# Another order of weight chunks, first products and attention fillers in a fused two-block transformer kernel

**Trace summary.** How to read it: one execution, slowest core, us unless ns; L and a number is a source line. 1 busy time by engine, 2 the same in 40 slices (tenths; PEclk the granted TensorE clock), 3 DMA queues, 4 the chain that set the end, 5 groups by cost and what they waited for, 6 DMA issues and landing times.

```text
span 2527.0 us, 40836 instructions
## 1 busy us (share of the span) xinstructions
PE 2470.1 (98%) x16888; PEld 2082.1 (82%) x16888; DVE 1314.4 (52%) x2034; ACT 997.9 (39%) x1520; POOL 50.9 (2%) x72
## 2 busy tenths in 40 slices
PE   8999999999999999999999999999999999998999
PEld 7998899998978888876457888887888887867999
DVE  5468775488763333345674443343433333365654
ACT  5346545366462222252374321224321225356432
POOL 0000000000000000000030000000000000021000
PEclk9999999999999999999999999999999999999999
DMA  6546546454442322234724222224232232543553
GB/s 250 181 148 247 181 167 207 161 184 151 151 170 81 124 84 90 101 117 156 286 98 150 96 97 100 89 103 151 95 113 85 89 119 89 189 157 131 177 185 108
DMA packets 66422, 357.61 MB, mean 142 GB/s; under 512 B 15440, under 2 KB 20688, under 8 KB 30032
## 3 DMA queue, kind: packets, MB, share of 16 engines
q1 hardware_dynamic: 66256, 355.25, 39.8%
HBM read 350.80 MB, written 1.05 MB: 139 GB/s over the span
## 4 chain that ended last, share of the span: by engine, by line
PE 92%; DVE 3%; DMA 2%; ACT 2%; issue 1%; POOL 0%; SPq 0%; DVEq 0%; ACTq 0%; POOLq 0%
PE psum L1341 16%; PE psum L1342 16%; PE psum L1343 16%; PE psum L836 11%; PE psum L873 7%; PE psum L875 7%; PE psum L874 7%; PE psum L953 1%; PE psum L959 1%; PE psum L954 1%; PE psum L1226 1%; DMA wring<-in_w_mod 1%; PE psum L984 1%; PE psum L986 1%; PE psum L985 1%; PE psum L1374 1%
## 5 line engine op out<-in xcount | busy, mean ns | idle before, releaser
L1925 ACT ACTIVATE w_hi<-wring 128x1024 fp32r<-128x1024 f32 (+1 forms) x240 | 273.3, 1143 | 524.1 <-PE psum L1343 517.7
L2545 DVE TENSOR_TENSOR w_lo<-wring,w_hi 128x1024 fp32r<-128x1024 f32 (+1 forms) x240 | 318.6, 1330 | 299.0 <-ACT w_hi L1925 298.7
L1341 PE MATMUL psum<-h_hi,w_hi 128*128 128x512 f32 (+1 forms) x1280 | 464.4, 363 | 0.0
L1342 PE MATMUL psum<-h_lo,w_hi 128*128 128x512 f32 (+1 forms) x1280 | 464.0, 363 | 0.0
L1343 PE MATMUL psum<-h_hi,w_lo 128*128 128x512 f32 (+1 forms) x1280 | 464.0, 363 | 0.0
L873 PE MATMUL psum<-h_hi,w_hi 128*128 128x256 f32 (+1 forms) x1176 | 354.0, 301 | 2.6 <-ACT slab L1864 1.2
L875 PE MATMUL psum<-h_hi,ring_lo 128*128 128x256 f32 (+1 forms) x1176 | 349.2, 297 | 0.0
L874 PE MATMUL psum<-h_lo,w_hi 128*128 128x256 f32 (+1 forms) x1176 | 348.5, 296 | 0.0
L2397 DVE TENSOR_TENSOR ring_lo<-wring,w_hi 128x1024 fp32r<-128x1024 f32 x208 | 247.1, 1223 | 163.2 <-ACT w_hi L1801 161.2
L1341 PEld LDWEIGHTS psum<-h_hi,w_hi 128*128 128x128 f32 x1280 | 241.6, 189 | 37.4
L1342 PEld LDWEIGHTS psum<-h_lo,w_hi 128*128 128x128 f32 x1280 | 241.7, 189 | 37.3
(11 more groups left out here) (216 smaller groups left out, 3534.3 us busy)
## 6 DMA issues: line engine op xcount, KB each, us to landing
wring<-in_w_b_ffn_in SPq DMA_DIRECT2D x80, 1024.0 KB, 4.9
wring<-in_w_mod SPq DMA_DIRECT2D x72, 1024.0 KB, 5.0
wring<-in_w_b_ffn_out SPq DMA_DIRECT2D x64, 704.0 KB, 4.0
wring<-in_w_b_merge SPq DMA_DIRECT2D x24, 1024.0 KB, 4.9
wring<-in_w_b_out SPq DMA_DIRECT2D x16, 1024.0 KB, 4.8
wring<-in_w_b_in SPq DMA_DIRECT2D x16, 1024.0 KB, 5.1
wring<-in_w_b_q SPq DMA_DIRECT2D x12, 1024.0 KB, 5.0
wring<-in_w_b_k SPq DMA_DIRECT2D x12, 1024.0 KB, 4.8
```

The source lines that it names most:

```text
L1341: nc.tensor.matmul(acc, wh[:, k, :], rhs_hi[k], start=(k == 0), stop=False)
L1342: nc.tensor.matmul(acc, wh[:, k, :], rhs_lo[k], start=False, stop=False)
L1925: A(part_piece(w_hi, q, i), raw_piece(c, i), ACT.Copy).then_inc(weights_rounded, 1)
L2545: V.tensor_tensor(part_piece(w_lo, q, i), raw_piece(c, i), part_piece(w_hi, q, i).bitcast(F32), ALU.subtract).then_inc(weights_split, 1)
```

**Old kernel.**

| | before |
|---|---|
| median of three executions | 2529.41 us (2528.78 to 2529.68) |
| the profiled execution, its own time | 2528.78 us |
| its span in the profile | 2527.0 us |
| TensorE products busy | 2470.1 us (98%) |
| TensorE weight loads busy | 2082.1 us (82%) |
| VectorE busy | 1314.4 us (52%) |
| ScalarE busy | 997.9 us (39%) |
| mean granted TensorE clock | 0.994 |

**Task.**

```python
def trunk_layer(xl, xc, c, c_ctx, prm, even, ctx_out, ropes):
    mod_l = adaln(c[:, None, :], prm)          # silu(cond) @ mod_w + mod_b, nine parts
    mod_c = adaln(c_ctx[None, None, :], prm)
    def half_ffn(x, m, name):
        sh, sc, g = m
        h = modulate(rms_norm_2(x, prm[name + "_norm"]), sh, sc)
        return x + 0.5 * g * swiglu(h, prm[name + "_w_in"], prm[name + "_w_out"])
    xl = half_ffn(xl, mod_l[0:3], "ffn1")
    xc = half_ffn(xc, mod_c[0:3], "ffn1")
    hl = modulate(rms_norm_2(xl, prm["mix_norm"]), mod_l[3], mod_l[4])
    hc = modulate(rms_norm_2(xc, prm["mix_norm"]), mod_c[3], mod_c[4])
    mixer = even_mixer if even else odd_mixer   # starts with hl @ prm["w_in"], hc @ prm["w_in"]
    ol, oc = mixer(hl, hc, prm, ctx_out, ropes)
    xl = xl + mod_l[5] * ol
    xl = half_ffn(xl, mod_l[6:9], "ffn2")
    ...
```

**Modification.** Four things are changed, and none alters what is computed. The order of the first products: the third feature tile (k = 2) of the first two output tiles comes behind all of the third output tile's first two feature tiles, with both of its parts together. The mixer's chunks: two `in` chunks stand in the ring ahead of the third and fourth modulation chunks, where before one stood behind the third; `hold` and `norm_mods` follow this. The half chunks of modulation: none behind the last spread of the mixer's norm, and the late ones in two places. The fillers: the tanh, the gates and the weight splits ("part") of the two attentions of the second block come in earlier steps, and in the second one a rope comes ahead of a weight split.

```diff
--- before.py
+++ after.py
@@ -89,16 +89,11 @@
 def first_passes(N):
 
     order = FIRST_SHORT if N == SEQ else FIRST
-    head, second, third, rest = order[0:4], order[4:6], order[6:8], order[8:]
-
-    def whole(groups):
-        return [(k, i, part) for k, i in groups for part in range(2)]
-
-    return ([(k, i, 0) for k, i in head] + [(k, i, 1) for k, i in head] + [(k, i, 0) for k, i in third] + whole(second)
-            + [(k, i, 1) for k, i in third] + whole(rest))
-
-
-CHAIN = {"b2.0.n1": (1, 0, 2, 0, 3), "b1.1": (1, 0, 1, 0, 2), "b2.1.n2": (1, 0, 1, 0, 2), "b2.0.nm": (1, 1, 1, 1, 1), "b2.1.nm": (1, 1, 1, 1, 1)}
+    head = order[0:4]
+    return [(k, i, 0) for k, i in head] + [(k, i, 1) for k, i in head] + [(k, i, part) for k, i in order[4:] for part in range(2)]
+
+
+CHAIN = {"b2.0.n1": (1, 0, 2, 0, 3), "b1.1": (1, 0, 1, 0, 2), "b2.1.n2": (1, 0, 1, 0, 2), "b2.0.nm": (1, 1, 1, 1, 0), "b2.1.nm": (1, 1, 1, 1, 0)}
 SECOND_AT = {"b2.1.n1": 3, "b2.1.n2": 1}
 ROUND_AT = {"b1.0": (KD, KD), "b2.0.n1": (0, 0), "b1.1": (KD - 2, KD - 2), "b2.1.n2": (KD - 2, KD - 2)}
 
@@ -120,17 +115,17 @@
     elif nm == "b2.0.att":
         for at, kind in ((0, "mean"), (1, "center"), (2, "square"), (3, "var"), (4, "invert"), (5, "scale")):
             out[at].append((kind, 0, 0))
-        for i, at in enumerate((6, 7, 8, 9)):
+        for i, at in enumerate((6, 6, 7, 8)):
             out[at].append(("tanh", 0, i))
-        for i, at in enumerate((7, 8, 9, 10)):
+        for i, at in enumerate((7, 7, 8, 9)):
             out[at].append(("gate", 0, i))
-        for piece, at in enumerate((5, 6, 12, 13)):
+        for piece, at in enumerate((5, 6, 7, 8)):
             out[at].append(("part", 0, piece))
     if nm.startswith("b1"):
         for c in range(1, 14):
             out[c].append(("split", l, c))
     if nm == "b2.1.att":
-        for piece, at in enumerate((6, 7, 16, 17)):
+        for piece, at in enumerate((4, 5, 7, 8)):
             out[at].append(("part", 1, piece))
     return out
 
@@ -174,9 +169,9 @@
     for l in range(2):
         ffn(f"b2.{l}.ffn1", f"b2.{l}.n1")
         between = [(f"mod{m}", 1, KD * 256) for m, _ in MODS[f"b2.{l}.nm"]]
-        plan += between[0:3] + [(f"b2.{l}.in", 1, KD * 256)] + between[3:]
+        plan += between[0:2] + [(f"b2.{l}.in", 2, KD * 256)] + between[2:]
         if l == 0:
-            plan += [("b2.0.in", 4, KD * 256)]
+            plan += [("b2.0.in", 3, KD * 256)]
             taps = [(f"mod{m}", 1, KD * 256) for m, _ in MODS["b2.0.conv"]]
             plan += taps[0:2] + [("b2.0.taps", 1, len(PE_CONV) * QUADS * P)]
             plan += [("b2.0.in", 2, KD * 256)] + taps[2:]
@@ -186,7 +181,7 @@
             mods("b2.0.heads")
         else:
             between = [(f"mod{m}", 1, KD * 256) for m, _ in MODS["b2.1.heads"]]
-            plan += [("b2.1.in", 7, KD * 256)] + between[0:3] + [("b2.1.in", 1, KD * 256)] + between[3:]
+            plan += [("b2.1.in", 6, KD * 256)] + between[0:3] + [("b2.1.in", 1, KD * 256)] + between[3:]
         fill(f"b2.{l}.att")
         plan += [(f"b2.{l}.out", 4, KD * 256)]
         ffn(f"b2.{l}.ffn2", f"b2.{l}.n2")
@@ -883,7 +878,9 @@
                 per = BANK // N
                 accs, chunks = {}, {}
                 for k, i, part in first_passes(N):
-                    if (k, i, part) == (2, 0, 0):
+                    if part == 0 and k == 0 and i == 2:
+                        late_mods(4)
+                    if part == 0 and k == 2 and i == 0:
                         late_mods(6)
                     if k == 0 and part == 0:
                         if i % 2 == 0:
@@ -1083,23 +1080,21 @@
 
             def hold(nm):
 
-                state["held"] = []
                 state["todo"] = [(m, a) for m in MODS.get(nm, []) for a in range(2)]
                 if nm == "b1.1":
                     state["held"] = [state["c"] + 1, state["c"] + 2]
                 if nm in ("b2.0.nm", "b2.1.nm"):
-                    state["held"] = [state["c"] + 3]
+                    state["held"] = [state["c"] + 2, state["c"] + 3]
                 if nm.replace(".n", ".ffn") in FFNS:
                     state["c"] += 1
                     state["held"] = [state["c"] + SECOND_AT.get(nm, len(MODS[nm]))]
-                state["skipped"] = list(state["held"])
 
             def norm_mods(n):
 
                 for (l, m), a in state["todo"][0:n]:
                     modulation(l, m, bank=state["rows_bank"], some=(a,))
-                    while a and state["c"] in state["skipped"]:
-                        state["c"] += 1
+                    if a and state["c"] in state["held"]:
+                        state["c"] += len(state["held"])
                 del state["todo"][0:n]
 
             def late_mods(at):
@@ -1361,8 +1356,10 @@
                 def first_pieces():
 
                     for k, i, part in first_passes(N):
-                        if (k, i, part) in ((2, 0, 0), (2, 2, 0)):
-                            late_mods(4 if i == 0 else 6)
+                        if part == 0 and k == 0 and i == 2:
+                            late_mods(4)
+                        if part == 0 and k == 2 and i == 0:
+                            late_mods(6)
                         if k == 0 and part == 0:
                             vacated(i)
                             pe.wait_ge(weights_split, piece_number(nm, 0, i) + 1)
@@ -2909,8 +2906,8 @@
             for i in range(len(head_norms("b2.1.heads")[1])):
                 scale_pieces("b2.1.heads", i)
                 if i == 4:
+                    rope_pieces("b2.1.heads")
                     split_chunk(projections[8])
-                    rope_pieces("b2.1.heads")
             attention("b2.1.att")
             add_mixer("b2.1", 1, 1, 2)
             add_mod_bias(1, 24, 32)
```

**Estimate beforehand.** TensorE was taken to bound the kernel, busy 2470 of 2527 us, so only its waits could change. The terms 7.4 + 1.0 - 1.0 gave +7.4 us, 2536.8 us; predicted 2536.5 us, between 2531 and 2541.

**After the run.** The kernel now needs 1.4% more time.

| | before | after |
|---|---|---|
| median of four executions | 2529.55 us (2528.78 to 2530.79) | 2565.11 us (2561.31 to 2568.67) |
| ratio | | 1.014, 95% interval 1.0122 to 1.0157 |
| span in the profile | 2527.0 us | 2562.5 us |
| TensorE products busy | 2470.1 us | 2481.9 us |
| mean granted TensorE clock | 0.994 | 0.987 |

What follows compares the result with a forecast made beforehand.

Steps and rivals of the forecast that it cites:

- The third `in` chunk takes a late slot: Both mixer projections: the third chunk's products start about 3.7 us later with the engine's hand-overs, 7.4 us over both layers.
- Half a chunk less behind the last spread: Mixer norms: the 0.67 us wait on the first `hi` tile lengthens by about 0.5 in each layer, 1.0 us.
- The sum of these is 8.4 us: Both mixers and their norms: 7.4 us for the late third `in` chunk plus 1.0 us for the `hi` tile waits.
- The order of first products: First output tiles: ready products go ahead of the tile k = 2; given nothing.
- The earlier fillers: Both attentions: last two weight splits, tanh and gates move from late steps into fuller ones, net -1 us over both.
- The tail wait of 1.51 us: Attention tail: this wait should go, and part of it come back earlier, net -1 us over both attentions.
- The largest effect comes from the order of the weight chunks: Four ring slots at both mixer projections: the third `in` chunk waits for the first one's slot, 7.4 us in all.

**Why the time rose by 35.6 us and the prediction missed it.**

The forecast was +7 us: 7.4 us for a weight chunk that arrives late in both mixers, 1.0 us for a longer wait in their norms, and 1.0 us gained in the attentions. The largest single cause of the measured 35.6 us is in none of these terms: 13 to 15 us come from loads that the diff does not touch. The position of 32 loads of a bias table depends on the chunk's number within its entry of the plan. The entry went from 1 + 7 to 2 + 6 chunks, and the loads went out one chunk later, 33 us by the trace (18 us for the chunk alone, the rest because the mixer itself ran late). VectorE waited 13.62 us for them in order, with the next weight split behind, and TensorE 10.53 us. Moving these loads alone in the kernel before took it from 2527.85 to 2541.57 us (ratio 1.0057, 1.0039 to 1.0074), and putting them back in the changed kernel took 14.7 us off. The late weight chunks and the earlier fillers (the operations moved to earlier steps of the attentions) cost 12.8 and 9.8 to 12.7 us.

1. "The third `in` chunk takes a late slot, free at 1110.2; its products start at 1117.6, 3.3 to 3.7 us late in each layer." Right: its load was issued at 1110.40, the products started at 1118.01, and the waits were 3.90 and 3.67 us.

2. "Half a chunk less behind the last spread adds 0.5 us of waiting in each layer." The wait grew as said, from 0.67 us to 1.24 us in both. Its price is not separated: the stage with the second norm was 0.8 us longer in the changed kernel, but also 0.9 and 1.2 us longer in two kernels in which this norm was as before.

3. "The sum of these is 8.4 us." With only the ring's order, the norm's half chunks and the first products changed, the kernel took 12.8 us more (1.0047, 1.0028 to 1.0065). The term was mis-sized, as the forecast had said that the change can act only through TensorE's waits. The granted clock fell to the lower level during each stall and stayed there for the first 3 us of products behind it, and the mixers were 5.1 and 4.9 us longer, not 3.7. Another 2.5 us of that profile lie in the first attention, at half clock, and came as well in a kernel that had nothing changed up to there.

4. "The order of first products is worth nothing." Right: the feed-forwards, which have it alone, kept their length within 0.1 us.

5. "The earlier fillers are worth -1 us." Wrong in sign: alone they cost 12.7 us (1.0046, 1.0028 to 1.0065), and 9.8 us on top of the new order of chunks. The step that failed was to take an operation next to a wait for its cause. The tail wait of 1.51 us was 1.39 us when the splits were gone from there, and 1.39 us in a kernel where they had stayed. In the second attention ScalarE now met a chunk that had not landed, waited 3.81 us, and held up the exponentials. With only those two splits moved from steps 6 and 7 to 4 and 5 the kernel was 5.0 us slower (1.0018, 1.0007 to 1.0028) with 2.79 us of TensorE's waiting at that place. The rope ahead of the last split, which the forecast did not mention, made TensorE wait 1.50 us more. In the first attention a full step of VectorE doubled a wait from 1.33 to 2.66 us; most of what that stage lost went with the half clock.

6. "The largest effect comes from the order of the weight chunks, through the third chunk's slot." This is the step that failed by most: it followed the weights through the ring and gave nothing to the other loads that are issued from the same queue at a position counted in chunks. The bias loads cost 13 to 15 us, against 5 us in each mixer for the late chunk. The line with `k == 4` stands in the function that issues all loads.

The three parts alone give 13.7 + 12.8 + 12.7 = 39.2 us, the whole 35.6. Each part is known to about 4.7 us, so within that they add up, and no large effect of one part on another is seen.

Two pages of the Trainium skill bear on this. "PSUM — Partial Sum Buffer", section "Engine vs sequencer instructions", states that the queues of ScalarE and VectorE are strictly first in, first out. The trace agrees: eight additions waited 13.62 us for a table, and the split behind them, whose data had landed, waited too. "Perfetto Trace Analysis", section 'What "DMA-bound" means', lists the issuing engine's sequencer as a limit of its own when its track is solid with DMA instructions. The trace agrees for 23 us: with the splits put ahead of the table, TensorE still waited 5.87 us for a chunk whose load stood behind the 32 small ones.

What stays open: how much of the first attention's loss is the filled step and how much is the clock that falls near there for other reasons. With that attention unchanged it had 10.2 us at half clock, and was 2.5 us longer, in two of the profiles, and was as before in two others. Splits of the last two places alone, gates alone, and the rope alone were not tried.

**What to carry to other kernels.**

Before moving work in a plan, list everything that is keyed to positions in it: loads, waits and counters that say "the fifth chunk of this entry" move with the entry, silently. For each engine that takes instructions in order, ask of an operation moved earlier whether its data has landed by then; if not, all behind it pays. And on a kernel that is 98% TensorE, a stall can cost more than its own length, since the clock may fall during it and the first products behind it then run at half clock.

**What the runs showed of the hardware that was not expected.**

The granted clock fell inside each new long wait, and what it cost was only the part that reached past the wait's end. The wait in the changed kernel lasted from 2198.52 to 2209.05, the lower level from 2201.53 to 2215.18, so 6.13 us of products ran at half clock. With the bias loads alone late, the wait lasted from 2183.55 to 2194.12, the lower level from 2188.12 to 2198.36: 4.24 us of products. With the splits put ahead of the table, the wait lasted from 2187.37 to 2193.24, the lower level from 2189.74 to 2196.57: 3.33 us of products. In the last two of these kernels the second mixer had 10.5 and 5.8 us more of waiting and was 12.5 and 7.4 us longer. The differences, 1.9 and 1.7 us, are about half of the 4.24 and 3.33 us. The stalls of 3.7 us in the second mixer had 3.4 to 6.8 us at the lower level, beginning inside the stall in all three kernels that had them.

Thirty-two loads of 64 KB took 23 to 27 us only to be issued from SyncE's queue, 0.62 us each by the median. A weight chunk of 1024 KB, half as many bytes as all of them together, took 0.33 us to issue and 5 us to land.
